# The first four modulation blocks by TensorE: weights stationary, one column of c moving

### Which function is being tuned?

```python
mod = jax.nn.silu(c) @ w_ada[l] + b_ada[l]          # c: 1 x 2048, w_ada: 2048 x 12288
sh_a, sc_a, gt_a, sh_f, sc_f, gt_f = [m[:, None, :] for m in jnp.split(mod, 6, axis=-1)]

h = rmsnorm(x, g_pre_attn[l]) * (1.0 + sc_a) + sh_a
proj = h @ w_in[l]
...
```

### What was edited?

TensorE multiplies the weights of the first four blocks itself: each 128x128 piece in RAW is the stationary operand, one column of silu(c) moves, and the 16 steps of the inner dimension accumulate in eight columns of PSUM bank 7. The column sums of these four blocks go, and VectorE only adds the eight columns to SHB. Blocks 0 and 1 stand ahead of the transposes of the normalized rows, blocks 2 and 3 behind them. A slot of the ring is released by TensorE after 16 products. The rest of the diff renumbers the semaphore values (SUMS, ada_out).

```diff
@@ TensorE
             pe.wait_ge(s.cact_ready, 1)
             pe.wait_ge(s.cols_ready, 2)
+
+            def ada_block(a):
+
+                wait(pe, s.ada_out, a)
+                for it in secs["ada"].items[8 * a:8 * a + 8]:
+                    pe.wait_ge(landed[it["slot"]], secs["ada"].landed(0, it))
+                    for kk in range(2):
+                        k = 2 * it["step"] + kk
+                        for t in range(8):
+                            at = kk * 1024 + t * P
+                            m = pe.matmul(PS[:, 7, t:t + 1], RAW[:, it["slot"], at:at + P], CACT[:, 0, k:k + 1],
+                                          start=k == 0 and t == 0, stop=k == NK - 1, skip_group_check=True)
+                    m.then_inc(s.ada_step, 2)
+
+            ada_block(0)
+            ada_block(1)
+            pe.wait_ge(s.ada_out, 2)
             pe.wait_ge(s.rows_normed, 1)
             turn(XN)
             pe.wait_ge(s.xt_out, 4)
-
-            used = [0, 0]
+            ada_block(2)
+            ada_block(3)
+
+            used = [4, 0]
...
-            for a in range(4):
-                ada_sum(a, None)
@@ VectorE
             def ada_columns(a):
 
                 at = 8 * a
-                dve.wait_ge(s.ada_sum, SUMS[a])
+                if a < 4:
+                    dve.wait_ge(s.ada_step, 16 * a + 16)
+                else:
+                    dve.wait_ge(s.ada_sum, SUMS[a])
...
-            dve.wait_ge(s.cact_ready, 1)
-            sec = secs["ada"]
-            for it in sec.items[0:8]:
-                ada_chunk(sec, it)
...
-            for it in sec.items[8:16]:
-                ada_chunk(sec, it)
+            ada_columns(0)
+            ada_columns(1)
...
-            for it in sec.items[16:32]:
-                ada_chunk(sec, it)
-                if it["j"] in (19, 23, 28):
-                    ada_columns((19, 23, 28).index(it["j"]))
+            ada_columns(2)
             ada_columns(3)
```

More of the change, by code:

```diff
@@ L85 @@
 SUMS_AT = {18: (4, None), 34: (5, None), 64: (6, None), 93: (7, 0), 95: (7, 1), 108: (8, 0), 110: (8, 1), 124: (9, None)}
-SUMS = [1, 2, 3, 4, 5, 6, 7, 9, 11, 12]
+SUMS = [0, 0, 0, 0, 1, 2, 3, 5, 7, 8]
 def qk_at(h, off):
@@ L1324, in _ @@
                 beside_first(h)
-            pe.wait_ge(s.ada_out, SUMS[-1])
+            pe.wait_ge(s.ada_out, 4 + SUMS[-1])
             pe.wait_ge(s.wo_out, 4)
@@ L1490, in ada_chunk @@
                     if k == 0:
-                        if 2 <= a <= ADA_BY_PE:
-                            dve.wait_ge(s.ada_sum, SUMS[a - 2])
+                        if a <= ADA_BY_PE:
+                            wait(dve, s.ada_sum, SUMS[a - 2])
                         if a > ADA_BY_PE:
@@ L1513, in ada_rows @@
                 dve.wait_ge(s.rows_in, 32)
-                n = SUMS[a] - 1 + hf
+                n = 4 + SUMS[a] - 1 + hf
                 dve.tensor_tensor(GGA[:, at:at + 512], PS[:, 7, :], B_ROW[:, at:at + 512], ALU.add).then_inc(s.ada_out, 1)
@@ L1824, in residual @@
                     dve.wait_ge(s.post_done, 2 * n + u + 1)
-            dve.wait_ge(s.ada_out, SUMS[-1])
+            dve.wait_ge(s.ada_out, 4 + SUMS[-1])
             dve.wait_ge(s.xh_ready, 8)
```

### What did one profiled run look like?

One profiled execution on the slowest core, in us unless ns is written; L12 is line 12 of the kernel. 1 busy time (PEld: TensorE's weight loads), 2 busy tenths in 40 slices (PEclk: granted clock), 3 DMA queues, 4 the chain that ended last, 5 costly groups with the idle time before them and its releaser, 6 DMA issues.

```text
span 2562.3 us, 27258 instructions
## 1 busy us (share of the span) xinstructions
PE 2379.8 (93%) x10764; PEld 1970.9 (77%) x10764; DVE 1681.7 (66%) x1810; ACT 1116.8 (44%) x1431; POOL 94.6 (4%) x62
## 2 busy tenths in 40 slices
PE   1399999959999999999949999999999999999997
PEld 1378788848888888788848888888888888888886
DVE  6898778968888888655553555565556555455564
ACT  2244666534444444344433433444444544454443
POOL 1000000001111111200000000000000001000000
PEclk9599999979999999999978999999999999999999
DMA  8998668938999999755524555555656567655553
GB/s 327 342 350 321 214 220 304 347 120 320 340 325 323 329 328 327 277 202 194 200 76 139 198 192 185 183 182 177 202 196 204 198 208 243 209 195 189 191 183 113
DMA packets 246611, 600.51 MB, mean 234 GB/s; under 512 B 11800, under 2 KB 12120, under 8 KB 239968
## 3 DMA queue, kind: packets, MB, share of 16 engines
q1 hardware_dynamic: 243520, 589.43, 65.9%
q0 software_dynamic: 2976, 9.49, 1.2%
HBM read 596.74 MB, written 2.13 MB: 234 GB/s over the span
## 4 chain that ended last, share of the span: by engine, by line
PE 89%; DVE 7%; ACT 2%; DMA 1%; issue 1%; DVEq 0%; SPq 0%; ACTq 0%
PE PS L1112 19%; PE PS L1114 18%; PE PS L1113 18%; PE PS L1087 9%; PE PS L1088 9%; PE PS L1091 9%; DVE BIAS L1498 3%; DMA RAW<-in_w_ada 1%; DVE LO L1480 1%; PE PS L1363 1%; DVE R L1566 1%; PE PS L1416 1%; PE PS L1194 0%; PE PS L1099 0%; PE PS L1169 0%
## 5 line engine op out<-in xcount | busy, mean ns | idle before, releaser
L1480 DVE TENSOR_TENSOR LO<-RAW,HI 128x1024 fp32r<-128x1024 f32 x808 | 1015.6, 1262 | 747.7 <-ACT HI L652 746.6
L652 ACT ACTIVATE HI<-RAW 128x1024 fp32r<-128x1024 f32 x808 | 854.1, 1060 | 1268.3 <-PE PS L1114 742.3
L1112 PE MATMUL PS<-HI,XH 128*128 128x512 f32 x2176 | 864.0, 397 | 18.0 <-DVE LO L1480 14.9
L1114 PE MATMUL PS<-HI,XL 128*128 128x512 f32 x2176 | 850.9, 391 | 0.0
L1113 PE MATMUL PS<-LO,XH 128*128 128x512 f32 x2176 | 850.3, 391 | 0.0
L1112 PEld LDWEIGHTS PS<-HI,XH 128*128 128x128 f32 x2176 | 410.7, 189 | 107.6 <-issue 20.8
L1114 PEld LDWEIGHTS PS<-HI,XL 128*128 128x128 f32 x2176 | 410.3, 189 | 87.0
L1113 PEld LDWEIGHTS PS<-LO,XH 128*128 128x128 f32 x2176 | 410.8, 189 | 83.0 <-issue 1.0
L1087 PE MATMUL PS<-HI,XH 128*128 128x512 f32 x1056 | 413.7, 392 | 18.7 <-DVE LO L1480 18.7
L1088 PE MATMUL PS<-LO,XH 128*128 128x512 f32 x1056 | 412.3, 390 | 0.0
L1498 DVE SCALAR_TENSOR_TENSOR BIAS<-RAW,CACT,BIAS 128x1024 f32<-128x1024 f32 x270 | 346.3, 1283 | 18.6 <-DMA RAW<-in_w_ada 11.0
(11 more groups left out here) (279 smaller groups left out, 989.3 us busy)
## 6 DMA issues: line engine op xcount, KB each, us to landing
RAW<-in_w_in SPq DMA_DIRECT2D x208, 1024.0 KB, 5.0
RAW<-in_w_ada SPq DMA_DIRECT2D x144, 1024.0 KB, 5.6
RAW<-in_w_gate SPq DMA_DIRECT2D x88, 512.0 KB, 4.6
RAW<-in_w_up SPq DMA_DIRECT2D x88, 512.0 KB, 5.6
RAW<-in_w_down SPq DMA_DIRECT2D x44, 1024.0 KB, 4.8
RAW<-in_w_out SPq DMA_DIRECT2D x32, 1024.0 KB, 5.2
RAW<-in_w_proj_b SPq DMA_DIRECT2D x16, 1024.0 KB, 5.1
RAW<-in_w_proj_a SPq DMA_DIRECT2D x16, 1024.0 KB, 5.1
```

The source lines that it names most:

```text
L652: act.activation(HI[:, (it["half"] + hf) % HLS, :], RAW[:, it["slot"], hf * 1024:(hf + 1) * 1024], ACT.Copy).then_inc(s.hi_ready, 1)
L1112: pe.matmul(o, xh, hi, start=start and kk == 0, stop=False)
L1114: m = pe.matmul(o, xl, hi, start=False, stop=stop and kk == 1)
L1480: dve.tensor_tensor(LO[:, slot, :], RAW[:, it["slot"], hf * 1024:(hf + 1) * 1024], HI[:, slot, :].bitcast(F32), ALU.subtract).then_inc(s.l ...
```

### How long did it take before?

| what | value |
|---|---|
| time, median of 3 runs (lowest to highest) | 2564.61 us (2564.38 to 2566.95) |
| profiled execution: its own time, its span | 2564.08 us, 2562.3 us |
| TensorE (PE) busy | 2379.8 us, 93% |
| VectorE (DVE) busy | 1681.7 us, 66% |
| ScalarE (ACT) busy | 1116.8 us, 44% |
| the chain that ended last, by engine | PE 89%, DVE 7%, ACT 2%, DMA 1%, issue 1% |
| VectorE's multiply-add of the modulation (L1498), whole kernel | x270, 346.3 us, 1283 ns each |
| the column sums on TensorE (L1169), whole kernel | x128 instructions, 20.7 us |

### Faster or slower?

Run time went up by 4.8%.

The kernel after the change takes 2690.67 us (median of 4 runs, 2686.65 to 2692.18), the kernel before beside it 2565.78 us (2564.38 to 2567.03). The ratio is 1.0484, 95% interval 1.0466 to 1.0503: 125 us slower. The execution that was profiled is the fastest of the four (2686.65 us), so the traces show 122.6 us of it (spans of 2684.9 and 2562.3 us).

What follows compares the result with a forecast made beforehand. VectorE paces the opening, then TensorE is busy almost without a break. On TensorE at half clock, 28 + 31 x 7.1 + about 9 = 257 us against 113 gives 2709 us; weighing fuller clocks, 2693 us, range 2630 to 2718 us.

Steps and rivals of the forecast that it cites:

- The main cause: Opening: single-column products on TensorE do not hold the full clock; 7.1 us per chunk at half, against VectorE's 2.63 us.
- the loss passes to the end undiminished: After the opening: TensorE is busy almost without a break, so a later start moves the end by as much.
- when TensorE can start: Opening: weights land from 28.06 us on, chunk 0 aside, so the sum takes 28 us plus 31 chunks.
- The sum: Opening, all at half clock: 28 + 31 x 7.1 + about 9 = 257 us against 113, 2709 us.
- VectorE's pace of 2.63 us per chunk: Opening before the change: 31 chunks from 28.06 to 109.46 us on VectorE, 2.63 us each.
- the clock of the first 30 us: Start of the opening: if still full, about eight chunks save 3.7 us each, giving 2680 us.
- A chunk: Opening on TensorE: two groups of eight products, 7.1 us at half clock, 3.4 us at full.
- The transposes and their copies: Now between the four blocks of the opening: about 9 us added (6.07 us by the profile before).
- The counter-case: Opening: a long full-clock stream of weight loads keeps 2.63 us per chunk, about 2565 us; faster 0.02, same 0.03.
- The forecast for the full clock throughout: Whole opening at full clock: 28 + 31 x 3.4 + 9 = 142 us, 2594 us; chance one in five.

### Why the prediction held in its total and missed in some of its steps

The forecast was 2693 us, in a range from 2630 to 2718 us; measured were 2690.67 us, against 2565.78 us before.

**The main cause was named, and the runs bear it out.** The forecast took products with one moving column not to hold the full clock, so that TensorE would be slower per chunk than VectorE. Products of a 128x128 stationary piece with one moving column do run at 1.2 GHz here, and at that clock TensorE needs 6.85 us for a chunk that VectorE did in 2.64 us. With 128 columns moving in the same number of products, the clock was full from 17.95 us on, a block took 28.85 us in place of 54.77 us and the kernel 2588.47 us. So the half clock costs about 102 of the 125 us (99.0 us on the start of the first projection). The other 22 to 23 us remain at the full clock, where a chunk takes 28.85 / 8 = 3.6 us, still more than 2.64 us, and where the transposes stand in line with the blocks (72.80 to 78.02 us).

**That the loss passes to the end undiminished** held: the first projection starts 122.0 us later, and from there to the end both kernels need 2446 us. With half of the products left out, 110 us came back, so the new order, the slots of the ring and the hand-overs are not where the time went.

**Missed: when TensorE can start.** The sum put the first chunk into the first 28.06 us and let the other 31 run from there, because the chain of waits showed one wait for weights from 9.30 to 28.06 us. That piece of the chain was one transfer from its issue to its landing, not an idle VectorE. VectorE's timeline before the change has four chunks done by 22.9 us and a wait of 5.20 us ahead of 28.08 us. After the change TensorE started at 11.92 us and never waited for weights. At 7.1 us a chunk its first would have been done at 19.0 us, so this step made the sum about 9 us too long. The same step gave VectorE's pace of 2.63 us per chunk by luck: 28 chunks, not 31, ran from 28.08 to 109.46 us, and 7.3 us of other work (from 38.73 to 46.04 us) stood among them.

**Missed: the clock of the first 30 us.** The forecast took its point between half clock throughout (2709 us) and a full clock in the first 30 us (2680 us), as the view of the kernel before showed 1.00 there and through the transposes. The first 30 us ran at the half clock: 256 instructions took 54.76 us from the first product on, and 54.77 us at a recorded 0.50. Nor was the clock full through the transposes before the change: the first entry of the clock record is a rise at 55.11 us, in their midst (they run from 50.20 to 56.27 us), and their starts go from 0.21 to 0.11 us apart there. The Trainium skill's page "TensorE: Matmul & The Clock Gate", section "Part 1: The HAM clock gate (the "warmup" mystery)", calls the throttled clock the default; the pace of the first block, 214 ns an instruction, agrees with that.

**Mis-sized: three smaller terms.** A chunk was put at 7.1 us from short bursts (3.57 us for 16 instructions). There the last instruction's 0.35 us counts in full, while in a stream the next one starts 0.214 us behind it, and a chunk takes 6.85 us: 8 us less over 32 chunks. The transposes and their copies were put at 9 us; they took 6.5 us (from 121.94 to 128.41 us), and the hand-overs between the blocks 0.8 us. And the clock stayed full behind the transposes until 132.0 us, which saved 3.2 us in block 2.

These errors have two signs. With half clock throughout the four blocks were to be in at 257 us; they were in at 235 us, 22 us earlier: 9 us by the start, 8 us by the price of a chunk, 2 us by the transposes and hand-overs, 3 us by the clock behind the transposes. The point lay 16 us below the sum at half clock, for a first stretch at full clock that did not exist. That the total fits within 3 us is luck: the two errors nearly cancel.

**The counter-case did not come about.** For the change to come out not slower, TensorE at the full clock was to keep VectorE's 2.63 us per chunk, and the time to be about 2565 us. With 128 columns and the clock full from 17.95 us on, the chunk took 3.6 us and the kernel 2588.47 us. The forecast for the full clock throughout, 2594 us, was 6 us above that.

### What carries over to other kernels?

Here a vector times a matrix on TensorE, with the matrix stationary, cost the loading of every piece (weight loads were busy for 215.5 us beside 215.8 us of products), and the one column bought nothing: 128 columns took hardly longer at the same full clock (113 ns an instruction against 110 ns). Before moving such a product from VectorE, compare that with VectorE's two passes at the clock that such a stream is granted, not at the one that the dense stages have. If the products are on the critical path, look at the distance between starts of instructions: with one column moving it was 214 ns, with 128 equal columns 113 ns for the same useful result. In a chain of waits, a transfer shown from issue to landing can hide work of the engine that waits for it; read the first start of the work from the engine's own timeline.

### What did the runs show that was not expected?

- A view shows a granted clock of 1.00 ahead of the first entry of the clock record, also where the clock was at half: the same 256 single-column instructions took 54.76 us there and 54.77 us at a recorded 0.50, and the record began with a rise to full (at 55.11 us in the kernel before, at 125.18 us in the kernel after). The instructions' durations have to confirm a 1.00.
- A fully busy TensorE stayed at the half clock: 256 single-column instructions in 54.77 us at a recorded 0.50, idle for none of it. The page "TensorE: Matmul & The Clock Gate" of the Trainium skill, section "Part 1: The HAM clock gate (the "warmup" mystery)", says that activity releases the throttle; being busy with these products did not, and here the measurement decides.
- A wide product of two instructions behind every eight single-column products (1.7 of 5.12 us) did not lift it either: the kernel took 2796.34 us, 106 us more.
- 128 moving columns in place of one made the same products nearly twice as fast (113 ns in place of 214 ns an instruction), by the clock: until it rose at 17.95 us, the instructions with 128 columns started 0.21 us apart too.
